# A decoder trunk on eight cores: layer 0's row norms through DRAM from tile 2 on, and a reordered first block

## The chip, the cores and the metric

One Trainium2 chip, all 8 cores. Each core computes one eighth of the tokens, with the same program and no exchange between cores. The metric is the device time of the slowest core in microseconds. Inside a core five engines work side by side, each through its own list of instructions in order: PE (TensorE, matmuls), ACT (ScalarE), DVE (VectorE), POOL (GpSimd) and SP (SyncE, which here only issues transfers). They wait for each other and for transfers through semaphores.

## The reference, cut to what matters

```python
D_MODEL = 1024; BATCH = 4; SEQ = 8192; DEPTH = 2

def rmsnorm(x, g):
    y = x * lax.rsqrt(jnp.mean(x * x, axis=-1, keepdims=True) + 1e-6)
    return y * g

def even_layer(h, w_in, conv_w, pool_w, pool_scale, w_out):      # layer 0
    xa, gb, gc, za, xp, zp = split(h @ w_in)                     # 1024 -> 6 x 512
    ya = short_gated_conv(xa, gb, gc, conv_w) * silu(za)         # gb * conv3(gc * xa)
    yb = multiscale_pool(xp, pool_w, pool_scale) * silu(zp)      # windows 2, 4, 8, 16
    return concat([ya, yb]) @ w_out

def odd_layer(h, w_in, ln_g, ln_b, w_s, b_s, w_out):             # layer 1
    u, v, z = split(h @ w_in)                                    # 1024 -> 3 x 1024
    v = layernorm(v, ln_g, ln_b)
    sv = einsum('hts,bnshc->bnthc', tril(w_s), chunks_of_128(v)) + b_s
    return (u * sv * silu(z)) @ w_out

for i in range(DEPTH):
    h = rmsnorm(x, pre_norm[i])
    x = x + rmsnorm(layer_i(h), post_norm[i])
```

What matters here is the `rmsnorm` in front of layer 0: every row of x is scaled by its own inverse norm, which needs the sum of squares over the row's 1024 elements.

## The kernel before, in words

A core has 4096 rows. They are worked in tiles of T = 512 rows (four row tiles of 128, here called units 0 to 3), NT = 8 tiles in each layer. Block k of the kernel is tile k of layer 0 for k = 0 to 7 and tile k - 8 of layer 1 for k = 8 to 15. The order of all work is written out by hand: `_order` (from L30) returns one list ORDER of steps (kind, k, j), and every engine's program runs through this one list and takes from each step what is its own. So the place of a step in ORDER is its place in the queue of each engine that has a part in it, of SP's too. In block k, p is the tile before and n the tile after.

The steps, by kind:

- `ldp` (k, u): SP loads row tile u of tile k into one of six ring buffers. From tile 2 (NPE = 2) on, it comes in four transfers of 128 KB that permute it: a partition holds 256-element pieces of four different rows. A ring buffer is free for the next load once its last user is done (`ring_free`, L356 on): ACT's `pre` for an `ldp`; the store and the square `sqn` for an `ldr`.
- `sq`, `ssum`, `var`: the sums of squares. For tiles 0 and 1 ACT squares a whole row tile with an accumulated sum (L648) and POOL adds eps and takes the power -0.5 (L1005, L1010). From tile 2 on ACT squares four 256-element pieces (L643), PE adds them over partitions with an fp32 matrix `blk` (`ssum`, L562), DVE adds eps (L767) and POOL takes the power (L1010).
- `pre`: ACT multiplies the row tile by its inverse norms into a bf16 buffer xs (L674 in four pieces from tile 2 on, L682 for tiles 0 and 1; in tile 0 DVE does half, L773).
- `tr`: the transpose into hT. Tiles 0 and 1 go through PE (L528) and are evicted by DVE (L805). From tile 2 on DVE transposes (L785), and `gm` (L790) scales hT by the gains of the norm; PE's first chunk of the next block waits for it.
- `A` (k, j), j = 0 to 3: PE makes four chunks xa, gc, za, gb (eight matmuls of 128x512 each, L484) into banks of psG; ACT evicts xa and za, DVE multiplies gc and gb; POOL makes the first term of the convolution (L1026).
- `conv`: DVE's two other terms (L831, L834) and POOL's product into yT (L1034).
- `B` (k, j): two chunks xp and zp; ACT evicts both, DVE makes the pooling from xp (L851 to L876).
- `fold` (j): in block 0 alone, PE multiplies a pooling matrix into the weights (L572) and ACT evicts it (L688).
- `out` (p, u): PE's output projection of the tile before, into psO (L620). ACT sums its squares (L751), `pvar` is DVE's eps (L952) and POOL's power (L1049), `pst` is DVE's scaling out of psO (L976) and POOL's addition to the row tile that `ldr` loaded (L1055). The next `out` waits for DVE's part.
- `st`: SP stores the row tile. `sqn` (called `own` and `end` in `_order`): ACT squares it once more (L659) for layer 1's norm; `rn` is POOL's power (L1015, L1020), `rst` SP's 2 KB store of it to DRAM, and `rld` SP's four loads of it, permuted, in layer 1 (L387).
- The constants of layer 1: behind `ldp` (2, 3) SP issues the loads of wst, wsn and cterm (L419 to L422); DVE works on them in blocks 2 (`mask`, `rsum`) and 3 (`cterm`, L924).

psG has six banks that the chunks take in turn, so a chunk waits for the eviction of the one six places before it. In a block of layer 0 from k = 2 on PE runs A0, B0, out 0, A1, out 1, B1, A2, out 2, B2, A3, out 3, B3; block 1 has another order for out 1 and B1's neighbours, as the printed list shows. In block 0, SP waits for the second quarter of Wout0 before it loads gpo (L414), and everything that it issues for block 1 stands behind that.

## Time and profile before

| what | value |
|---|---|
| median of 3 runs | 937.21 us |
| lowest, highest of them | 936.96, 1050.46 us |
| profiled execution, its own time | 936.67 us |
| its span (first to last instruction, slowest core) | 935.1 us |
| spans of the 8 cores | 932.8 to 935.1 us |
| busy: PE, DVE, ACT, POOL | 98%, 62%, 44%, 44% of the span |
| granted TensorE clock, mean of a core | 0.994 to 0.999 of 2.4 GHz |
| moved by DMA | 122.12 MB, 131 GB/s on average |

The profiled execution is one run of the program on all cores; times in its rows are counted from the first instruction of the slowest core. Busy time is the time in which an engine had an instruction running. Matmuls are pipelined: sixteen 128x512 matmuls of 379 ns each take 3.45 us, 0.216 us apart.

### The profile page before, as it was taken

The numbers are of one execution on the slowest core, as the hardware profiler recorded it, in microseconds if no ns is written. First come the engines' busy times: TensorE is split into PE (matmuls) and PEld (weight loads), VectorE is DVE, ScalarE is ACT, GpSimd is POOL, SyncE is SP. The second block draws the span as 40 slices with busy tenths as digits, with TensorE's granted clock in tenths as the row PEclk, the third lists the DMA queues.
The fourth block names the chain that finished last, engine by engine and source line by source line (L and its number), as shares of the span: only waits on it lengthen the run. The fifth ranks groups of instructions, "written<-read, shape, count | busy, mean of one in ns | idle before, by whom it ended". The sixth has DMA issues, their size and how long they took to land.

```text
span 935.1 us, 15990 instructions; the slowest of 8 cores (932.8 to 935.1 us)
## 1 busy us (share of the span) xinstructions
PE 918.0 (98%) x4634; PEld 431.6 (46%) x4634; DVE 582.1 (62%) x977; ACT 407.4 (44%) x911; POOL 409.9 (44%) x376
## 2 busy tenths in 40 slices
PE   6999999999999999999999999999999999999997
PEld 3554444444444444444444444444444444444443
DVE  3575687968868686786845455464554644655435
ACT  4263655564564545534345343334324243243312
POOL 5333436553553544435544453443534434444442
PEclk9999999999999999999999999999999999999999
DMA  8998333745666242435979525233332334231142
GB/s 179 175 209 244 113 114 113 136 128 148 109 152 163 91 136 91 136 99 131 219 185 186 153 97 129 86 118 114 116 110 111 116 91 152 77 134 46 66 139 113
DMA packets 65382, 122.12 MB, mean 131 GB/s; under 512 B 13440, under 2 KB 42368, under 8 KB 65296
## 3 DMA queue, kind: packets, MB, share of 16 engines
q1 hardware_dynamic: 59968, 104.18, 37.9%
q0 software_dynamic: 5328, 16.91, 11.8%
q8 instruction: 40, 0.66, 0.3%
q14 instruction: 46, 0.38, 0.2%
HBM read 104.39 MB, written 33.57 MB: 148 GB/s over the span
## 4 chain that ended last, share of the span: by engine, by line
PE 89%; DMA 4%; ACT 2%; issue 2%; DVE 1%; POOL 1%; DVEq 0%; SPq 0%; POOLq 0%; ACTq 0%
PE psG L484 53%; PE psO L620 22%; PE psG L585 12%; DMA ring<-x 2%; DMA Win<-win 2%; PE psG L598 2%; PE psG L620 1%; DVE tmpw L851 1%; ACT xs L674 1%; POOL small L1010 1%; ACT xs L648 0%; DVE hT L785 0%; ACT xs L682 0%; ACT Win L688 0%; ACT tmpo L751 0%
## 5 line engine op out<-in xcount | busy, mean ns | idle before, releaser
L484 PE MATMUL psG<-hT,Win 128*128 128x512 bf16 (+1 forms) x2592 | 570.1, 376 | 1.4 <-DMA Win<-win 1.2
L484 PEld LDWEIGHTS psG<-hT,Win 128*128 128x128 bf16 x2592 | 250.7, 98 | 285.3 <-issue 5.1
L1055 POOL TENSOR_TENSOR ring<-ring,tmpo 128x1024 f32<-128x1024 f32 x60 | 146.3, 2438 | 81.6 <-DVE tmpo L976 80.0
L751 ACT ACTIVATE tmpo<-psO 128x1024 f32<-128x1024 f32 x60 | 61.4, 1023 | 147.6 <-PE psO L620 147.6
L1049 POOL TENSOR_TENSOR small<-small 128x1 f32<-128x1 f32 x64 | 42.4, 662 | 172.9 <-DVE small L952 165.2
L620 PE MATMUL psO<-Wout,yT 128*128 128x512 bf16 x512 | 115.7, 379 | 0.0
L585 PE MATMUL psG<-Wv,hT 128*128 128x512 bf16 x512 | 113.1, 379 | 0.1
L620 PE MATMUL psO<-Win,yT 128*128 128x512 bf16 x464 | 104.9, 379 | 0.0
L724 ACT ACTIVATE vbuf<-psG,small 128x512 bf16<-128x512 f32 x64 | 46.3, 774 | 127.0 <-DVE small L889 127.0
L1044 POOL TENSOR_TENSOR yT<-tmpa,tmps 128x512 bf16<-128x512 f32 x64 | 80.7, 1270 | 41.1 <-DVE tmps L895 40.7
L674 ACT ACTIVATE xs<-ring,small 128x256 bf16<-128x256 f32 x224 | 93.4, 498 | 3.5 <-POOL small L1010 3.5
L976 DVE SCALAR_TENSOR_TENSOR tmpo<-psO,small,gpo_sb 128x1024 f32<-128x1024 f32 x60 | 76.6, 1277 | 16.6 <-POOL small L1049 16.6
L952 DVE TENSOR_SCALAR small<-small 128x1 f32<-128x1 f32 x63 | 9.6, 153 | 122.0 <-ACT tmpo L751 120.0
L733 ACT ACTIVATE tmps<-psG 128x512 f32<-128x512 f32 x64 | 38.1, 597 | 101.1 <-PE psG L484 98.0
L895 DVE TENSOR_TENSOR tmps<-psG,tmps 128x512 f32<-128x512 f32 x64 | 44.0, 688 | 59.8 <-PE psG L484 55.9
L585 PEld LDWEIGHTS psG<-Wv,hT 128*128 128x128 bf16 x512 | 50.1, 98 | 60.7 <-issue 2.2
L620 PEld LDWEIGHTS psO<-Wout,yT 128*128 128x128 bf16 x512 | 50.1, 99 | 59.3
L620 PEld LDWEIGHTS psO<-Win,yT 128*128 128x128 bf16 x464 | 45.4, 98 | 54.8
L785 DVE STREAM_TRANSPOSE hT<-xs 128x1024 bf16<-128x1024 bf16 x56 | 68.6, 1233 | 1.7 <-ACT xs L674 1.7
L1026 POOL TENSOR_SCALAR tmpc<-hbuf,cstA 128x512 f32<-128x512 f32 x32 | 22.1, 691 | 93.1 <-DVE hbuf L820 74.9
L1034 POOL TENSOR_TENSOR yT<-tmpc,tmps 128x512 bf16<-128x512 f32 x32 | 41.8, 1307 | 29.5 <-DVE tmpc L834 28.8
L904 DVE SCALAR_TENSOR_TENSOR tmpa<-psG,cstA,cterm 128x512 f32<-128x512 f32 x64 | 46.9, 742 | 9.5 <-POOL yT L1044 9.5
(92 smaller groups left out, 756.5 us busy)
## 6 DMA issues: line engine op xcount, KB each, us to landing
ring<-x SPq DMA_DIRECT2D x72, 512.0 KB, 5.7
...
```

The source lines that it names most:

```text
L484: i = e.matmul(out=dst, lhsT=Win[:, slot, dk, :], rhs=rhs[:, dk, :], start=(dk == 0), stop=(dk == 7))
L585: i = e.matmul(out=bank(s, part), lhsT=hT[par(k)][:, dk, j * 128:(j + 1) * 128], rhs=Wv[:, dk, eh * 512:(eh + 1) * 512], start=(dk == 0), ...
L620: i = e.matmul(out=pso(k, j)[:, eh * 512:(eh + 1) * 512], lhsT=yT[par(k)][:, ck, j * 128:(j + 1) * 128], rhs=Wout[l][:, ck, eh * 512:(eh + ...
L674: i = e.activation(out=xi.rearrange("p (c g i) -> p c g i", c=8, g=4)[:, :, g, :], in_=row("ldp", k, j)[:, g * 256:(g + 1) * 256].rearrang ...
L724: e.activation(out=vbuf[:, j, eh * 512:(eh + 1) * 512], in_=bank(("V", k, j), f"v{eh}"), func=AF.Identity, bias=c_ln(k, j, 16, 17), scale= ...
L751: e.activation(out=tmpo[nOut[s] % 2][:, :], in_=pso(k, j), func=AF.Square, scale=RD, accum_out=c_pss(k, j)).then_inc(a_po, 1)
L785: e.transpose(out=hT[par(k)][:, :, j * 128:(j + 1) * 128], in_=xs[(nXs["pre", k, j] - 1) % 4].rearrange("p (c t) -> p c t", c=8)).then_inc ...
L895: e.tensor_tensor(out=tmph[b][:, :], in0=bank(s, "u"), in1=tmph[b][:, :], op=ALU.mult).then_inc(d_uz, 1)
L904: e.scalar_tensor_tensor(out=tmpv[b][:, :].rearrange("p (c t) -> p c t", c=4), in0=bank(s, "s").rearrange("p (c t) -> p c t", c=4), scalar ...
L976: e.scalar_tensor_tensor(out=tmpo[n % 2][:, :], in0=pso(k, j), scalar=c_pr(k, j), in1=gpo[:, l, :], op0=ALU.mult, op1=ALU.mult).then_inc(d ...
L1044: e.tensor_tensor(out=yT[par(k)][:, j, :], in0=tmpv[n % 2][:, :], in1=tmph[n % 2][:, :], op=ALU.mult).then_inc(g_yh, 1)
L1055: e.tensor_tensor(out=x_in[:, :], in0=x_in[:, :], in1=tmpo[n % 2][:, :], op=ALU.add).then_inc(g_add, 1)
```

## The change

For tiles 2 to 7 of layer 0 the steps `sq`, `ssum` and `var` are gone. In their place, for tile m = k + 2 in block k (for tiles 2 and 3 both in block 1):

- `ldn` (m, u): SP loads the row tile a second time, as it lies (one transfer of 512 KB), into half of vbuf (`nat`). There are two such buffers; units 0 and 2 share one, 1 and 3 the other.
- `sqx` (m, u): ACT squares it whole, in place, with the sum in one column.
- `rx` (m): POOL adds eps and takes the power for all four units.
- `xst` (m): SP stores the 128x4 norms to DRAM (xn, 2 KB). `xld` (m): SP waits for that store and loads them permuted in four small transfers into the columns that `pre` reads.

`sqn` now writes its squares to a buffer of its own (junk) and waits for the `sqn` just before. PE's `fold` 0 comes before the fourth chunk of A(0,1); tile 1's transposes 2 and 3 come before the second chunk of B(0,3), 0 and 1 before B(-1,3); POOL makes half of tile 1's normalisation, and ACT the other half. DVE's `var` and PE's `ssum` with its matrix and bank are gone.

```diff
         def nxt(*kinds):
-            return [] if last else [(kind, n, i) for kind, i in kinds
-                                    if n < NT or kind not in ("sq", "ssum", "var")]
+            return [] if last else [(kind, n, i) for kind, i in kinds]
+
+        def ahead(*kinds, m=k + 2):
+            return [(kind, m, i) for kind, i in kinds] if NPE < m < NT else []
...
-            st += [("sq", 1, 1), ("var", 1, 1), ("fold", 0, 2), ("pre", 1, 0), ("pre", 1, 1)]
-            st += [("A", 0, 3), ("sq", 1, 2), ("var", 1, 2), ("A", -1, 3), ("tr", 1, 0), ("tr", 1, 1), ("B", -1, 2)]
-            st += [("sq", 1, 3), ("var", 1, 3), ("pre", 1, 2), ("fold", 0, 3), ("pre", 1, 3), ("conv", 0, 3), ("B", 0, 2), ("tr", 1, 2)]
-            st += [("tr", 1, 3), ("late", 0, 2), ("B", -1, 3), ("B", 0, 3)]
+            st += [("fold", 0, 2), ("sq", 1, 1), ("var", 1, 1), ("A", 0, 3), ("pre", 1, 0), ("sq", 1, 2), ("var", 1, 2)]
+            st += [("A", -1, 3), ("pre", 1, 1), ("B", -1, 2), ("fold", 0, 3), ("sq", 1, 3), ("var", 1, 3), ("pre", 1, 2)]
+            st += [("B", 0, 2), ("pre", 1, 3), ("conv", 0, 3), ("tr", 1, 0), ("tr", 1, 1), ("tr", 1, 2), ("tr", 1, 3)]
+            st += [("late", 0, 2), ("B", -1, 3), ("B", 0, 3)]
         elif k == 1:
 
-            st += head
-            st += [("A", k, 0), ("B", k, 0), ("out", p, 0), ("pvar", p, 0), ("conv", k, 0), ("pst", p, 0)] + mid1
-            st += [("A", k, 1)] + nxt(("sq", 0), ("sq", 1)) + [("conv", k, 1), ("out", p, 1), ("pvar", p, 1)] + own(0)
-            st += [("pst", p, 1)] + mid2 + [("B", k, 1)] + nxt(("ssum", 0), ("var", 0), ("sq", 2))
-            st += [("A", k, 2)] + nxt(("sq", 3), ("pre", 0), ("pre", 1)) + [("out", p, 2), ("pvar", p, 2)] + own(1) + [("conv", k, 2)]
-            st += [("pst", p, 2)] + mid3 + nxt(("tr", 0)) + [("B", k, 2)] + nxt(("ssum", 1), ("var", 1), ("tr", 1))
-            st += [("A", k, 3)] + nxt(("pre", 2), ("pre", 3), ("tr", 2), ("tr", 3), ("gm", 0))
-            st += [("out", p, 3), ("pvar", p, 3), ("conv", k, 3)] + own(2) + [("pst", p, 3), ("B", k, 3)]
+            st += [("ldn", n, 0), ("ldn", n, 1)] + head
+            st += [("A", k, 0), ("sqx", n, 0), ("sqx", n, 1), ("ldn", n, 2), ("ldn", n, 3)]
+            st += [("B", k, 0), ("out", p, 0), ("pvar", p, 0), ("conv", k, 0), ("pst", p, 0)] + mid1
+            st += [("A", k, 1), ("sqx", n, 2), ("sqx", n, 3), ("conv", k, 1), ("out", p, 1), ("pvar", p, 1), ("rx", n, 0)] + own(0)
+            st += [("xst", n, 0), ("xld", n, 0), ("pst", p, 1)] + ahead(("ldn", 0), ("ldn", 1)) + mid2 + [("B", k, 1)]
+            st += [("A", k, 2)] + ahead(("sqx", 0)) + nxt(("pre", 0), ("pre", 1)) + [("out", p, 2), ("pvar", p, 2)] + own(1)
+            st += ahead(("sqx", 1)) + [("conv", k, 2), ("pst", p, 2)] + mid3 + ahead(("ldn", 2), ("ldn", 3)) + nxt(("tr", 0))
+            st += [("B", k, 2)] + nxt(("tr", 1)) + [("A", k, 3)] + nxt(("pre", 2), ("pre", 3), ("tr", 2), ("tr", 3), ("gm", 0))
+            st += ahead(("sqx", 2), ("sqx", 3)) + [("out", p, 3), ("pvar", p, 3), ("conv", k, 3)] + ahead(("rx", 0), ("xst", 0)) + own(2) + [("pst", p, 3), ("B", k, 3)]
         elif layer_of(k) == 0:
-            st += head
-            st += [("A", k, 0)] + nxt(("sq", 0), ("sq", 1))
-            st += [("B", k, 0)] + prv(("out", 0)) + end + nxt(("ssum", 0), ("var", 0)) + prv(("pvar", 0)) + [("conv", k, 0)]
-            st += prv(("pst", 0)) + mid1
+            st += ahead(("xld", 0), m=n) + ahead(("ldn", 0), ("ldn", 1)) + head
+            st += [("A", k, 0)] + ahead(("sqx", 0), ("sqx", 1))
+            st += [("B", k, 0)] + prv(("out", 0)) + end + prv(("pvar", 0)) + [("conv", k, 0)]
+            st += prv(("pst", 0)) + mid1 + ahead(("ldn", 2), ("ldn", 3))
             st += [("A", k, 1)] + nxt(("pre", 0), ("pre", 1)) + [("conv", k, 1)]
-            st += prv(("out", 1), ("pvar", 1)) + own(0) + done[0:1] + nxt(("sq", 2)) + prv(("pst", 1)) + mid2 + done[1:]
+            st += prv(("out", 1), ("pvar", 1)) + own(0) + done[0:1] + ahead(("sqx", 2)) + prv(("pst", 1)) + mid2 + done[1:]
             if k == 2:
                 st += [("mask", 2, 0)]
             if k == NT - 1:
                 st += [("wuz", k, h) for h in range(3)]
-            st += [("B", k, 1)] + nxt(("sq", 3), ("tr", 0))
-            st += [("A", k, 2)] + nxt(("ssum", 1), ("var", 1), ("tr", 1))
+            st += [("B", k, 1)] + ahead(("sqx", 3)) + nxt(("tr", 0))
+            st += [("A", k, 2)] + nxt(("tr", 1))
             st += prv(("out", 2), ("pvar", 2)) + own(1) + [("conv", k, 2)] + [("rsum", 2, 0)] * (k == 2) + [("cterm", 3, 0)] * (k == 3)
-            st += prv(("pst", 2)) + mid3 + nxt(("pre", 2), ("pre", 3)) + [("B", k, 2)]
+            st += ahead(("rx", 0)) + prv(("pst", 2)) + mid3 + ahead(("xst", 0)) + nxt(("pre", 2), ("pre", 3)) + [("B", k, 2)]
...
+        nat = lambda u: vbuf[:, 2 * (u % 2):2 * (u % 2) + 2, :].rearrange("p t e -> p (t e)").bitcast(F32)
+        c_xss = lambda k, u: small[:, 370 + par(k) * 8 + u:371 + par(k) * 8 + u]
+        c_xr = lambda k: small[:, 374 + par(k) * 8:378 + par(k) * 8]
...
+                if kind == "ldn":
+                    if k == NPE and u < 2:
+                        e.wait_ge(p_tr, nTr["tr", -1, 0])
+                        e.wait_ge(s_ident, 1)
+                    else:
+                        e.wait_ge(a_sqx, nSqx["sqx", k, u - 2] if u > 1 else nSqx["sqx", k - 1, u + 2])
+                    e.dma_start(out=nat(u), in_=x_d[k * T + u * 128:k * T + u * 128 + 128, :]).then_inc(s_nat[u % 2], 16)
+                if kind == "xst":
+                    e.wait_ge(g_xr, nRx["rx", k, 0])
+                    e.dma_start(out=xn_d[k, :, :], in_=c_xr(k)).then_inc(s_xst[par(k)], 16)
+                if kind == "xld":
+                    e.wait_ge(s_xst[par(k)], 16 * (k // 2))
+                    if k < 2 * NPE:
+                        e.wait_ge(a_xs, max(nPre["pre", k - 2, 3], nPre["pre", -1, 0]))
+                        e.wait_ge(d_xs, max(nPre[q] for q in nPre if q[1] < 1))
+                        e.wait_ge(g_xs, 4)
+                    else:
+                        e.wait_ge(a_xs, nPre["pre", k - 2, 3])
+                    for a in range(4):
+                        e.dma_start(out=c_r(k, 0, 16)[32 * a:32 * a + 32, :].rearrange("j (g u) -> j g u", g=4),
+                                    in_=xn_d[k, :, :].rearrange("(g j) u -> j g u", j=32)
+                                    ).then_inc(s_xld[par(k)], 16)
...
+                        if s == ("B", 0, 3) and i == 1:
+                            transposes(1, 2)
+                            transposes(1, 3)
+                        if s == ("A", 0, 1) and i == 3:
+                            fold(0)
...
+                elif kind == "sqx":
+
+                    e.wait_ge(s_nat[j % 2], 16 * ((k - NPE) * 2 + j // 2 + 1))
+                    if k >= NPE + 2:
+                        e.wait_ge(g_xr, nRx["rx", k - 2, 0])
+                    e.activation(out=nat(j), in_=nat(j), func=AF.Square, scale=RD,
+                                 accum_out=c_xss(k, j)).then_inc(a_sqx, 1)
...
+                elif kind == "rx":
+                    xss = small[:, 370 + par(k) * 8:374 + par(k) * 8]
+                    e.wait_ge(a_sqx, nSqx["sqx", k, 3])
+                    e.tensor_scalar(out=xss, in0=xss, scalar1=EPS, scalar2=0.0, op0=ALU.add,
+                                    op1=ALU.add).then_inc(g_xeps, 1)
+                    e.wait_ge(g_xeps, nRx[s])
+                    if k >= NPE + 2:
+                        e.wait_ge(s_xst[par(k)], 16 * (k // 2 - 1))
+                    e.tensor_tensor(out=c_xr(k), in0=xss, in1=neghalf(4), op=ALU.pow).then_inc(g_xr, 1)
...
+                elif kind == "pre" and k == 1:
+                    xi = xs[(nXs["pre", k, j] - 1) % 4]
+                    e.wait_ge(g_r, nVar["var", k, j])
+                    e.tensor_scalar(out=xi.rearrange("p (c a i) -> p a c i", c=8, a=4)[:, 2:4],
+                                    in0=row("ldp", k, j).rearrange("p (a c i) -> p a c i", a=4, c=8)[:, 2:4],
+                                    scalar1=c_r(k, j, j + 1), scalar2=0.0, op0=ALU.mult, op1=ALU.add).then_inc(g_xs, 1)
+                    if j == 1:
+                        conv_first(("A", 0, 3))
```

## Rows read from the trace of the kernel before

**Rows 1.** The page: busy time, share of the span and instructions of PE.

```profile
PE 918.0 (98%) x4634; PEld 431.6 (46%) x4634; DVE 582.1 (62%) x977; ACT 407.4 (44%) x911; POOL 409.9 (44%) x376
```

**Rows 2.** Timeline of PE, first block (start, us, work, [idle before <-releaser]).

```profile
34.18 0.35 PE L484 MATMUL psG<-hTh,Win 128*128 128x16 bf16 x8 [0.31 <-ACT Win L688]
...
64.33 0.61 PE L528 MATMUL psG<-identb,xs 128*128 128x128 bf16 x8 [1.24 <-ACT xs L682]
```

**Rows 3.** Groups of instructions by form: one on POOL (busy, mean ns, idle before).

```profile
L1026 POOL TENSOR_SCALAR tmpc<-hbuf,cstA 128x512 f32<-128x512 f32 x32 | 22.1, 691 | 93.1 <-DVE hbuf L820 74.9 <-DVE hbuf L810 17.9 <-issue 0.2
```

**Rows 4.** Timeline of PE, blocks 1 and 2.

```profile
96.06 0.28 PE L562 MATMUL psG<-small,cst_sb 128*128 128x8 f32 x2
96.20 7.07 PE L484 MATMUL psG<-hT,Win 128*128 128x512 bf16 x32
...
124.33 10.85 PE L484 MATMUL psG<-hT,Win 128*128 128x512 bf16 x48 [0.21 <-DVE hT L790]
...
145.51 3.62 PE L620 MATMUL psO<-Wout,yT 128*128 128x512 bf16 x16
```

**Rows 5.** Timeline of ACT, block 1.

```profile
87.74 0.60 ACT L704 ACTIVATE tmps<-psG 128x512 f32<-128x512 f32 x1 [2.86 <-PE psG L484]
...
104.12 3.30 ACT L674 ACTIVATE xs<-ring,small 128x256 bf16<-128x256 f32 x8 [0.25 <-POOL small L1010]
...
108.32 1.04 ACT L659 ACTIVATE vbuf<-ring 128x1024 bf16<-128x1024 f32 x1
...
122.28 1.00 ACT L751 ACTIVATE tmpo<-psO 128x1024 f32<-128x1024 f32 x1
```

**Rows 6.** Timeline of SP's queue.

```profile
66.11 0.33 SPq L415 DMA_DIRECT2D gpo_sb<-gpo  x1
...
124.87 7.38 SPq L436 DMA_DIRECT2D x<-ring  x2
...
207.67 0.35 SPq L403 DMA_DIRECT2D ring<-x  x1
...
407.68 2.18 SPq L387 DMA_DIRECT2D small<-rn  x4
```

**Rows 7.** The load of cterm issued at 78.84: time to landing.

```profile
DMA to landing us min/median/max: 11.6/11.6/11.6
```

**Rows 8.** Window 70:90 (busy us, count by engine; PEclk; DMA share; GB/s).

```profile
70.00:90.00 20.00, 20.00 (x94) 9.02 (x93) 12.29 (x22) 6.37 (x17) 5.98 (x5) 1.00 1.00 262
```

**Rows 9.** Timeline of POOL, block 2.

```profile
150.79 0.55 POOL L1049 TENSOR_TENSOR small<-small 128x1 f32<-128x1 f32 x1 [0.74 <-DVE small L952]
...
151.82 1.04 POOL L1020 TENSOR_TENSOR small<-small 128x4 f32<-128x4 f32 x1
```

**Rows 10.** The 512 KB store issued at 89.4: time to landing.

```profile
DMA to landing us min/median/max: 2.6/2.6/2.6
```

**Rows 11.** The 2 KB store of norms issued at 227.6: time to landing.

```profile
DMA to landing us min/median/max: 8.1/8.1/8.1
```

**Rows 12.** The 512 KB load issued at 95.1: time to landing.

```profile
DMA to landing us min/median/max: 3.5/3.5/3.5
```

**Rows 13.** Timeline of DVE, blocks 1, 2 and 3.

```profile
112.64 2.00 DVE L851 TENSOR_TENSOR tmpw<-xpbuf 128x514 f32<-128x514 f32 x1
...
118.82 0.68 DVE L824 TENSOR_TENSOR tmps<-psG,tmps 128x512 f32<-128x512 f32 x1
...
134.65 0.71 DVE L851 TENSOR_TENSOR tmpw<-xpbuf 128x526 f32<-128x526 f32 x1 [0.21 <-ACT xpbuf L712]
...
142.29 1.28 DVE L976 SCALAR_TENSOR_TENSOR tmpo<-psO,small,gpo_sb 128x1024 f32<-128x1024 f32 x1 [0.43 <-POOL small L1049]
...
219.97 0.15 DVE L952 TENSOR_SCALAR small<-small 128x1 f32<-128x1 f32 x1 [1.79 <-ACT tmpo L751]
...
222.09 3.20 DVE L924 SCALAR_TENSOR_TENSOR cterm<-Wv,cstA,cterm 128x128 f32<-128x128 f32 x8
```

**Rows 14.** Chain of waits in order of time, around the start of block 4.

```profile
232.41 14.09 PE psG L484 x64
```

More of the change, by code:

```diff
@@ L20 @@
 NA = 112
-NA2 = 256
+NA2 = 128
 RING = 6
@@ L372, in _ @@
                 kind, k, u = s
+                if kind == "ldn":
[20 more added lines that the diff above has]
+                                    ).then_inc(s_xld[par(k)], 16)
+                if kind == "rst":
+                    e.wait_ge(g_rn, nRn["rn", k, 0])
+                    e.dma_start(out=rn_d[k, :, :], in_=c_nr(k)).then_inc(s_rst[par(k)], 16)
+                if kind == "rld":
+                    e.wait_ge(s_rst[par(k)], 16 * ((k - NT) // 2 + 1))
+                    e.wait_ge(a_xs, nPre["pre", k - 2, 3])
+                    for a in range(4):
+                        e.dma_start(out=c_r(k, 0, 16)[32 * a:32 * a + 32, :].rearrange("j (g u) -> j g u", g=4),
+                                    in_=rn_d[k - NT, :, :].rearrange("(g j) u -> j g u", j=32)
+                                    ).then_inc(s_rld[par(k)], 16)
                 if kind == "spread":
@@ L503, in rows_ready, with transposes, fold @@
                     e.wait_ge(d_hT, nHT["tr", 0, 3])
+            def transposes(k, j):
+                s = ("tr", k, j)
+                rows = HAL if k < 0 else 128
+                xi = xs[(nXs["pre", k, j] - 1) % 4]
+                dst = bank(s, "t").bitcast(BF16)
+                e.wait_ge(a_xs, nPre["pre", k, j])
+                if k < 1:
+                    e.wait_ge(d_xs, nPre["pre", k, j])
+                else:
+                    e.wait_ge(g_xs, j + 1)
+                bank_free(s, "t")
+                for dk in range(8):
+                    i = e.transpose(out=dst[:, dk * 128:dk * 128 + rows], in_=xi[0:rows, dk * 128:(dk + 1) * 128],
+                                    identity=identb[0:rows, 0:rows])
+                i.then_inc(p_tr, 1)
+            def fold(j):
+                e.wait_ge(s_plw, 16)
+                e.wait_ge(s_wxp[j], 16)
+                for dk in range(8):
+                    part = f"f{dk // 4}"
+                    if dk % 4 == 0:
+                        bank_free(("fold", 0, j), part)
+                    i = e.matmul(out=bank(("fold", 0, j), part)[:, dk % 4 * 128:dk % 4 * 128 + 128],
+                                 lhsT=wxp[:, j, dk * 128:(dk + 1) * 128], rhs=plw[:, j, :], start=True, stop=True)
+                    if dk % 4 == 3:
+                        i.then_inc(p_fold, 1)
             def warm(n):
@@ L519, in _ @@
                         e.wait_ge(s_ident, 1)
[L520 to L530 removed]
+                    if k < 1 or j < 2:
+                        transposes(k, j)
                     if k == 0 and j == 3:
@@ L721, in _ @@
                     elif j == 0:
-                        e.wait_ge(a_sqn, nSqn["sqn", NT - 2, 2])
+                        e.wait_ge(a_sqx, nSqx["sqx", NT - 1, 3])
                     for eh in range(2):
```

180 lines of the change are left out of this document (66 added, 114 removed).

## The prediction

> **What bounds the kernel now.** I read the page first, then the timeline of PE, the windows, the chain of waits, and last the timelines of SP, ACT, DVE and POOL over the blocks that the change touches. PE is busy 918.0 us, 98% of the span [rows 1]; after the first 65 us its timeline has almost no gap. So another engine costs time only where it makes PE wait, and what PE loses is never got back. The profiled execution took 936.67 us, 1.6 over its span; the median of the runs is 937.2, so 0.5 is added to a sum made against the profile. 2% of this kernel (about what a measurement of it can tell from no change) is 18.7 us.
>
> **The first block.** fold 0 goes one chunk earlier, so its evictions are ready and PE's 0.31 us wait at 34.18 goes. The transposes of tile 1 move back by a chunk and more, to where the normalised rows are ready, since POOL takes half of each normalisation from ACT: the 1.24 us before tr(1,3) goes [rows 2]. Against it, the last two transposes now stand one chunk (1.73 us) before block 1, and DVE has to evict both in that time: I put 0.4 us late. POOL carries four halves of 0.7 us (its own 128x512 scaling by a scalar takes 691 ns) [rows 3]. I take 1.3 us gained; ends 0 (POOL or DVE late) and 2.0 (neither).
>
> **What is removed later.** For tiles 2 to 7 there were 24 times four squares on ACT, 12 sums over partitions on PE, and 12 adds on DVE and powers on POOL behind them. On the path lies PE's part alone: the sum starts at 96.06, the next chunk at 96.20 [rows 4], 12 x 0.14 = 1.7 us. The rest lies beside PE, but for one place: PE waits 0.21 us at 124.33 for tile 2's scaling [rows 4].
>
> **What is added.** 24 loads of 512 KB (ldn), 24 whole-row squares (sqx) on ACT, six small stores (xst) and six quartets of small loads (xld). All transfers are issued by SP, which takes its list in order. ACT's own work falls: a square of a whole row is 1.04 us until the next instruction [rows 5], and the reads of three more sums go. The cost is in waits. I follow them in absolute times of this profile, because the wait that starts them, SP's for the weights, does not depend on PE.
>
> *Tile 2's loads.* SP goes on at 66.1 [rows 6]. What it now issues until 79.8 ends with cterm, landing 11.6 us after 78.84, at 90.4 [rows 7]. The core moves 262 GB/s in the 20 us before that, with all DMA engines busy [rows 8]. ldn(2,0) and ldn(2,1) go ahead of these, 1.05 MB, 4.0 us at that rate: cterm lands at 94.4. ldn(2,2) and ldn(2,3), issued right behind it, land at 96.4 and 98.4. ACT, after evicting A(1,1) at 87 (88.3 before [rows 5], less the 1.3), stands at sqx(2,2), with out(0,1), B(1,1) and A(1,2) behind it, and ends sqx(2,3) at E = 98.4 + 1.3 = 99.7. Bounds: E = 96 if the two extra loads slip in for nothing, 102 if the store at 89.4 and the others go between.
>
> *Its round trip.* rx stands on POOL behind pvar(0,1), so behind ACT's 1.2 us for out(0,1); POOL's three steps of this kind take 2.07 us (150.79 to 152.86) [rows 9]: xst is issued at E + 3.7. No row shows a 2 KB store from an idle queue. The 512 KB store at 89.4 landed in 2.6 us, the 2 KB one at 227.6, right behind eight loads, in 8.1 [rows 10, 11]. SP has here stood waiting with an empty queue, so I take 2.6, and keep 8.1 as the other end. SP waits for that landing before the four issues of xld (2.2 us, as at 407.68) [rows 6], and ldn(3,0) stands behind them; a 512 KB load from an idle queue lands in 3.5 us [rows 12]. 2.6 + 2.4 + 3.5 = 8.5: ldn(3,0) is there at E + 12.2.
>
> The Trainium skill (DMA: Bandwidth & Descriptors, the section on the anatomy of one DMA) gives about 2.0 us as the fixed cost of any transfer, mostly the receipt of the write; the trace's 2.6 for a store agrees with it, and by 2.0 each round trip would be 0.6 us shorter. Its rules for kernel authors say to issue early and wait late, which speaks against this order: SP waits for xst at once.
>
> *Tile 2 to block 2.* ACT stands at sqx(3,0), in front of pre(2,0), until E + 13.4. Behind it are two pre (3.3 us the pair), out(0,2), sqn, sqx(3,1), B(1,2), A(1,3) at some 1.1 each, and two pre again: 12.2 us [rows 5]. pre(2,3) ends at P = E + 25.6 = 125.3; before, the next instruction starts at 122.3. DVE is later still: its B(1,2) starts at E + 20.8, is 6.9 us from the end of A(1,3) (112.64 to 119.50) [rows 13], and then come two transposes and the first scaling, 2.7 us. Block 2 starts at P + 4.8 = 130.1, not 124.3.
>
> *Block 2.* In SP's list ldp(3,1), which waits for pre(2,3), stands before st(0,2), and that before ldn(3,2) and ldn(3,3). Before, st(0,2) went out at 124.87, 2.6 us after pre(2,3) [rows 6]. So these two are issued at P + 2.8 and land at P + 6.8 and P + 8.3, behind quarter loads and a store. ACT stands at sqx(3,2) and ends sqx(3,3) at P + 9.6; then out(0,3), and on POOL conv(1,3) and rx: xst(3) goes at P + 15.7. The round trip of 8.5 brings ldn(4,0) to P + 24.2 and ldn(4,1) to P + 25.7. ACT stands at sqx(4,0) in front of B(2,0), evicting it at P + 27.6. From there DVE's chain B(2,0), conv, pst(1,0) took 8.9 us, 0.8 of it idle (134.65 to 143.57) [rows 13], and out(1,1) waits for pst(1,0): it starts at P + 35.8 = 161.1. Before it started at 145.5 [rows 4]: 15.6 us later.
>
> *Later blocks.* A block is 55.9 us (124.3 to 236.1 for two) [rows 4, 14]. xst goes out some 49 us into it, behind eight loads as the store at 227.6 does, and xld and ldn(m,0) wait for it across the border; ACT's two squares are then over at 10.7 us instead of 9.0, and out(p,1) has 1.9 us of room (143.57 to 145.51). I put 0.5 us for all of them, at most 4. ldn(m,2) follows ldr(p,2), issued at 207.67 [rows 6], which itself waits for the square just ahead of sqx(m,2) on ACT. It lands 4.6 us later; ACT stands 5.5 us and DVE's B(k,1) starts 5.1 us late. In block 3 DVE has 1.8 us of idle at 219.97 [rows 13] and 0.4 behind it to make that good, and PE already waits there 0.28 us for it (14.09 against 64 x 0.2158) [rows 14]: 2.8 us lost. Blocks 2, 4 and 5 have not the 3.2 us of cterm on DVE (at 222.09) [rows 13], and take the delay: 0.
>
> **Sum.** +15.6 to out(1,1), which holds the first block's gain and three of the twelve sums; nine sums, -1.3; block 3, +2.8; the borders, +0.5: +17.6. 936.7 + 17.6 + 0.5 = 955 us. With E at 96, landings 0.5 us faster and a quiet block 3 it is 947; with E at 102 and stores that take 5 us, 964.
>
> **Rivals.** *All loads in time* (faster). Its place is ACT's queue at sqx(2,2) and sqx(3,2): if the rows are there when ACT comes, no wait is added and the gains stand alone: 1.3 + 1.7 + 0.2 = 3.2 us, 934. It decides from ldn(2,3) landing by 88 and ldn(3,3) by P + 1. For it: DMA has room after 90. Against it: the full windows [rows 8] and SP's wait for pre(2,3) before ldn(3,2). Chance 0.16.
>
> *Only the second stall.* If tile 2's loads land early, P is 118.1 (A(1,3) evicted by 114.8 and one pair of pre), out(1,1) starts at 153.9, 8.4 late; with the rest 947.5. SP's order alone is enough for it. Chance 0.12.
>
> *The third load's wait counts in every block.* If DVE's idle time lies elsewhere than behind B(k,1), blocks 2 to 5 pay 5.1 us each instead of 2.8 once: 955 + 17.6 = 973. For it: ACT is in front of everything DVE does; against it: block 3 is the only one where hT was late before. Chance 0.10.
>
> **Chances.** The forecast 0.62, from 947 to 964. Some four tenths of it and the last rival lie beyond 956: slower by over 2% 0.36. All that leaves PE's path is under 4 us, so faster by over 2% 0.01. The range 940 to 968 leaves out the faster rival, the slowest one, and the forecast's tail.
>
> **What would show it.** In the new profile: no sum over partitions on PE; block 1 starting near 67; ACT idle up to 12 us before sqx(2,2), released by a DMA into vbuf; SP idle at xld for the landing of xn; PE idle before block 2 by 5 us or more, before out(1,1) by some 9, and before block 4 by 3. The forecast is wrong if ldn(2,3) lands before 90, if SP issues ldn(4,0) before 140, or if ACT's waits at sqx leave PE's timeline whole.

## The result and the profile after

The kernel after takes 991.8 us (median of 4 runs) against 937.1 us: 1.059 times, interval 1.0577 to 1.0602. The prediction was 955 us, 940 to 968: the sign was right, the size was not. The profiled execution has a span of 991.6 us. In some executions the cores of one die show a lower clock and take longer; such executions are left out, and where nearly all were so (e13, e14, e15 below), the median span of the other die's cores is compared instead.

The page, with PE's share down from 98% to 93% [rows 1], and the kernel's work on PE hardly changed:

```profile
PE 926.8 (93%) x4610; PEld 430.0 (43%) x4610; DVE 577.8 (58%) x965; ACT 392.5 (40%) x767; POOL 403.7 (41%) x380
```

So the time went into PE's idle time. PE's timeline from 60 us on, in pieces (start, us, work, [idle before <- what ended it]):

```profile
66.29 10.52 PE L511 MATMUL psG<-hT,Win 128*128 128x512 bf16 x48 [0.44 <-DVE hT L836]
...
123.79 5.05 PE L655 MATMUL psO<-Wout,yT 128*128 128x512 bf16 x16 [6.18 <-POOL yT L1085]
...
133.74 7.39 PE L511 MATMUL psG<-hT,Win 128*128 128x512 bf16 x32 [1.44 <-DVE hT L821]
...
169.83 5.92 PE L655 MATMUL psO<-Wout,yT 128*128 128x512 bf16 x16 [12.99 <-POOL yT L1085]
...
245.41 5.68 PE L655 MATMUL psO<-Wout,yT 128*128 128x512 bf16 x16 [17.69 <-POOL yT L1085]
...
326.57 5.34 PE L511 MATMUL psG<-hT,Win 128*128 128x512 bf16 x24 [2.66 <-ACT xpbuf L748]
```

Three places hold most of it: out(0,3) at 123.79, out(1,1) at 169.83 (145.51 before [rows 4]) and out(2,1) at 245.41. `POOL yT L1085` is only the last semaphore the profile names. In the kernel `out` waits for DVE's `pst` of the unit before (L1007). DVE's timeline before out(2,1) has it at the end of a stretch that began when ACT evicted xp at last:

```profile
237.36 0.71 DVE L882 TENSOR_TENSOR tmpw<-xpbuf 128x526 f32<-128x526 f32 x1 [20.61 <-ACT xpbuf L748]
...
243.77 1.28 DVE L1007 SCALAR_TENSOR_TENSOR tmpo<-psO,small,gpo_sb 128x1024 f32<-128x1024 f32 x1
```

ACT's timeline says why it was late (the lines of `sqx`, L681):

```profile
97.10 1.06 ACT L681 ACTIVATE vbuf<-vbuf 128x1024 f32<-128x1024 f32 x1 [10.91 <-DMA vbuf<-x]
...
99.32 0.19 ACT L681 ACTIVATION_READ_ACCUMULATOR vbuf<-vbuf 128x1 f32 x1
...
114.50 1.06 ACT L681 ACTIVATE vbuf<-vbuf 128x1024 f32<-128x1024 f32 x1 [11.00 <-DMA vbuf<-x]
...
158.63 1.06 ACT L681 ACTIVATE vbuf<-vbuf 128x1024 f32<-128x1024 f32 x1 [15.40 <-DMA vbuf<-x]
...
234.23 1.06 ACT L681 ACTIVATE vbuf<-vbuf 128x1024 f32<-128x1024 f32 x1 [21.30 <-DMA vbuf<-x]
```

and SP's queue says why the loads are late:

```profile
103.06 0.33 SPq L390 DMA_DIRECT2D xn<-small  x1
107.18 1.74 SPq L400 DMA_DIRECT2D small<-xn  x4
109.03 0.84 SPq L387 DMA_DIRECT2D vbuf<-x  x2
...
200.66 0.38 SPq L390 DMA_DIRECT2D xn<-small  x1
201.13 0.75 SPq L415 DMA_DIRECT2D rsum<-rsum_sb  x1
225.05 0.33 SPq L418 DMA_DIRECT2D Wv<-rsum  x1
225.53 1.74 SPq L400 DMA_DIRECT2D small<-xn  x4
227.37 0.84 SPq L387 DMA_DIRECT2D vbuf<-x  x2
```

The first group is the stall that was forecast: SP waits 4.1 us for `xst` and only then issues `xld` and the next `ldn`. The second was not: between 201 and 225 SP stands at step `spread`: it stores layer 1's row sums (1024 elements of 4 bytes, transposed on the way), waits until they have landed, and loads them back. In the kernel before it stood there for 19 us, with nothing urgent behind it:

```profile
173.70 0.39 SPq L375 DMA_DIRECT2D rsum<-rsum_sb  x1
193.23 0.33 SPq L378 DMA_DIRECT2D Wv<-rsum  x1
```

Now `xld(4)` and `ldn(5,0)` stand behind it.

A smaller thing: the sixteen matmuls of `out` behind each long wait take 5.05, 5.92 and 5.68 us instead of 3.62. The windows show the clock there (columns as in [rows 8]):

```profile
140.00:160.00 20.00, 15.27 (x70) 6.37 (x67) 6.42 (x11) 4.48 (x11) 7.51 (x6) 1.00 0.20 73
160.00:180.00 20.00, 10.17 (x37) 4.19 (x38) 11.93 (x20) 10.38 (x22) 8.75 (x9) 0.66 0.42 116
```

PE was idle for 12.99 us, and the granted clock is 0.66 of 2.4 GHz over this window, a mixture of 1.2 and 2.4. The three groups together cost 5.8 us (16.65 - 3 x 3.62).

### The profile page after: what moved, and what is told of

Read it like the earlier page. It is cut to its first block, busy times and chain, and to the rows that moved or that the text cites. A ratio compares the mean times of both kernels' runs of the same rounds, so it can differ in the third digit from the quotient of the medians.

```text
span 991.6 us, 15911 instructions; the slowest of 8 cores (980.5 to 991.6 us)
## 1 busy us (share of the span) xinstructions
PE 926.8 (93%) x4610; PEld 430.0 (43%) x4610; DVE 577.8 (58%) x965; ACT 392.5 (40%) x767; POOL 403.7 (41%) x380
## 3 DMA queue, kind: packets, MB, share of 16 engines
q1 hardware_dynamic: 67744, 116.76, 40.3%
## 4 chain that ended last, share of the span: by engine, by line
PE 67%; DMA 14%; DVE 5%; issue 4%; SPq 3%; POOL 3%; ACT 2%; DVEq 0%; ACTq 0%; POOLq 0%
PE psG L511 37%; PE psO L655 17%; PE psG L620 11%; DMA vbuf<-x 6%; DMA rsum<-rsum_sb 2%; DMA Wout<-wout 2%; DVE tmpw L882 2%; DMA xn<-small 2%; SPq L436 2%; PE psG L633 1%; PE psG L655 1%; POOL yT L1085 1%; DMA x<-ring 1%; DMA Win<-win 1%; DVE tmpc L862 1%
## 5 line engine op out<-in xcount | busy, mean ns | idle before, releaser
L655 PE MATMUL psO<-Wout,yT 128*128 128x512 bf16 x512 | 121.5, 392 | 43.0 <-POOL yT L1085 39.8
L787 ACT ACTIVATE tmpo<-psO 128x1024 f32<-128x1024 f32 x60 | 61.4, 1024 | 134.5 <-PE psO L655 134.5
L1007 DVE SCALAR_TENSOR_TENSOR tmpo<-psO,small,gpo_sb 128x1024 f32<-128x1024 f32 x60 | 76.6, 1276 | 15.4 <-POOL small L1100 15.4
L882 DVE TENSOR_TENSOR tmpw<-xpbuf 128x526 f32<-128x526 f32 (+3 forms) x32 | 27.1, 848 | 80.8 <-ACT xpbuf L748 80.7
L681 ACT ACTIVATE vbuf<-vbuf 128x1024 f32<-128x1024 f32 x24 | 25.4, 1056 | 111.2 <-DMA vbuf<-x 110.8
## 6 DMA issues: line engine op xcount, KB each, us to landing
Win<-win POOLq DMA_DIRECT2D x8, 512.0 KB, 12.2
Wout<-wout POOLq DMA_DIRECT2D x4, 512.0 KB, 23.8
```

Source lines behind the costliest of these rows:

```text
L655: i = e.matmul(out=pso(k, j)[:, eh * 512:(eh + 1) * 512], lhsT=yT[par(k)][:, ck, j * 128:(j + 1) * 128], rhs=Wout[l][:, ck, eh * 512:(eh + ...
L787: e.activation(out=tmpo[nOut[s] % 2][:, :], in_=pso(k, j), func=AF.Square, scale=RD, accum_out=c_pss(k, j)).then_inc(a_po, 1)
L882: e.tensor_tensor(out=dst[:, lo:hi], in0=src[:, lo:hi], in1=src[:, lo - ws:hi - ws], op=ALU.add).then_inc(d_sum, 1)
L1007: e.scalar_tensor_tensor(out=tmpo[n % 2][:, :], in0=pso(k, j), scalar=c_pr(k, j), in1=gpo[:, l, :], op0=ALU.mult, op1=ALU.mult).then_inc(d ...
```

## The experiments

Two questions: is it the loads' place in SP's list or the traffic itself, and what does the row sums' store do? The expectations call the first answer the theory of order or of the queue, the second that of contention, of the engines or of the bytes. Ratios are to the kernel before, run on the same chip, with their intervals behind them.

**e1: split `spread`.** The store stays at its place; SP's wait for it and the load back move to block 3, behind `ldn(5,3)`, as a step `spread2`.

```diff
                 if kind == "spread":
                     e.wait_ge(s_rows, 1)
                     e.dma_start(out=rsum_d.rearrange("h t -> t h"), ...)
+                if kind == "spread2":
                     e.wait_ge(s_masked, 2)
                     e.wait_ge(s_rout, 16)
```

> The changed kernel with the step spread cut in two: SP issues the store of the row sums where it did, and waits for it and loads it back only in block 3, behind ldn(5,2) and ldn(5,3). Order theory (each loss is a wait of ACT at sqx that comes from the place of ldn in SP's list, and the added bytes cost nothing): the 17.7 us of PE's idle before out(2,1), the 2.1 us of slow matmuls behind it and a part of what block 4 loses go, so 992 - 22 = 970 us, 966 to 974. Contention theory (the 12.6 MB of added loads make every transfer late wherever it is issued): ldn(5,0) is late all the same, 985 us or more.

Measured: 991.3 us, ratio 1.0568 (1.0547 to 1.0589). A miss for the theory of SP's wait: nothing moved. SP's queue in that run:

```profile
202.14 0.38 SPq L390 DMA_DIRECT2D xn<-small  x1
202.62 0.79 SPq L415 DMA_DIRECT2D rsum<-rsum_sb  x1
220.21 1.96 SPq L400 DMA_DIRECT2D small<-xn  x4
```

SP no longer waits for the row sums, but `xst(4)`, 2 KB and issued ahead of them, now takes 18 us to land.

**e6: the same, with the store on ACT's queue.**

```diff
-  SP:  if kind == "spread": ... e.dma_start(out=rsum_d.rearrange("h t -> t h"), ...)
+  ACT: if kind == "spread": ... e.dma_start(out=rsum_d.rearrange("h t -> t h"), ...)
```

> As e1, but ACT instead of SP issues the store of the row sums. Queue theory (the row sums, 1024 elements of 4 bytes, hold what stands behind them in the same queue, here ldn(5,0) and ldn(5,1), wherever SP's own waits are): on another queue they hold nothing of SP's, PE's 18 us before out(2,1) go and the slow matmuls behind, 991 - 21 = 970 us. Engine theory (they keep the 16 DMA engines themselves busy, 0.82 of the time at 76 GB/s in the changed kernel): ldn(5,0) shares with them and is late as before, 985 to 991 us.

Measured: 984.2 us, 1.0505 (1.049 to 1.052). Again `xst(4)` at 197.81 lands 19.4 us later, and PE's wait before out(2,1) stays at 17.6. Other cores of this run tell more. On cores 0, 5 and 6 `xst(4)` had landed within 8 us, about when ACT issued the row sums, and SP went on; but then `ldn(5,0)` and `ldn(5,1)`, on SP's queue, took 15.4 to 25.5 us to land (5.9 to 9.9 on the same cores of e12 below), and PE still waited 12.4 to 17.3. Core 0's:

```profile
199.01 0.40 ACTq L667 DMA_DIRECT2D rsum<-rsum_sb  x1
201.52 0.85 SPq L387 DMA_DIRECT2D vbuf<-x  x2
DMA to landing us min/median/max: 17.4/21.5/25.5
```

So most of it is not the queue: the small elements hold up transfers of the other queue too. The 7 us gained against e1 fit the queue's theory, but are far from its 21.

**e12: the row sums stored as they lie.** The kernel after with this edit alone: 128 pieces of 32 bytes; the broadcast load brings them back in that order, and `cterm` reads them with a stride, so the result stays the same.

```diff
-  e.dma_start(out=rsum_d.rearrange("h t -> t h"), in_=rsum[:, :], ...)
+  e.dma_start(out=rsum_d.rearrange("h t -> (h t)").rearrange("(p g) -> p g", g=8), in_=rsum[:, :])
...
-  in0=wm[:, h * 128:(h + 1) * 128]
+  in0=wm.rearrange("p (t g) -> p g t", g=8)[:, h, :]
```

> The kernel after with one edit alone: the row sums stored as they lie (128 pieces of 32 bytes), cterm reading them with a stride. Theory of the small elements: ldn(5,0), xst(4) and xld(4) behind the store are no longer held up by it, PE's 17.7 us before out(2,1) falls to 5 us or less and some 2 us of slow matmuls go: 974 us (970 to 978). If the loss of block 3 is SP's order as in block 2, the time stays at 985 to 992.

Measured: 974.1 us, 1.0394 (1.0379 to 1.041), as expected: 17.8 us by one access pattern. In PE's timeline out(2,1)'s wait is 5.45 instead of 17.69, which gives 12.2; another 6.0 come from the small waits of blocks 3 to 5, and the slow matmuls behind out(2,1), which were expected to go, did not (6.57 us). SP's queue shows the store over in 9 us instead of 24:

```profile
197.66 0.71 SPq L415 DMA_DIRECT2D rsum<-rsum_sb  x1
206.92 0.32 SPq L418 DMA_DIRECT2D Wv<-rsum  x1
```

The Trainium skill (DMA: Bandwidth & Descriptors, the rules for kernel authors) says that a strided last dimension becomes one descriptor per element and should be rearranged. The runs agree: SP's queue has 66848 packets in e12 and 67744 in the kernel after, 896 fewer, which is 1024 less 128. And they give the price: 1024 elements landed in 23.8 us and 128 pieces in 9.2.

**e2, e3, e4: SP's list.** e2 puts `ldn(m,0)` and `ldn(m,1)` ahead of `xld` in the blocks from 2 on. e3 does that in block 1 too, puts `ldn(m,2)`, `ldn(m,3)` ahead of `st(p,0)`, `ldr(p,2)`, and has e1's split. e4 adds the loads of wst, wsn and cterm behind `ldn(2,3)`.

```diff
-            st += ahead(("xld", 0), m=n) + ahead(("ldn", 0), ("ldn", 1)) + head
+            st += ahead(("ldn", 0), ("ldn", 1)) + ahead(("xld", 0), m=n) + head
...
-            st += prv(("pst", 0)) + mid1 + ahead(("ldn", 2), ("ldn", 3))
+            st += prv(("pst", 0)) + ahead(("ldn", 2), ("ldn", 3)) + mid1 + [("spread2", 3, 0)] * (k == 3)
```

> The changed kernel with ldn(m,0) and ldn(m,1) ahead of xld in the blocks from 2 on, spread left whole. Order theory: block 2's wait before out(1,1), 13 us, loses the round trip of xst(3) and xld(3), some 8 us, and with it the slow matmuls behind it, 2 us; block 3 keeps its loss, since ldn(5,0) still stands behind spread; blocks 4 and 5 lose 2 to 3 us less. 992 - 12 = 980 us, 976 to 984. Contention theory: 990 us or more.

> Both of the above; also ldn(m,2) and ldn(m,3) ahead of st(p,0) and ldr(p,2), and in block 1 ldn(3,0), ldn(3,1) ahead of xst(2) and ldn(3,2), ldn(3,3) ahead of ldp(3,0). The same work and the same bytes as the changed kernel. Order theory: what stays is the wait at sqx(2,2) for loads that stand behind those of the constants of layer 1, and what pre(2,0) loses by it, 5 to 9 us in blocks 1 and 2; 940 us, 936 to 946. Contention theory: 955 us or more, with PE idle in blocks 3 to 5.

> As the one before, with the loads of wst, wsn and cterm behind ldn(2,3) instead of ahead of it. Order theory: ldn(2,3) lands by 93 and PE waits for nothing in block 1 but a few us at most; 935 us, 932 to 939, which is the time before less the 1.7 us of the sums and the 2 us of the first block, give or take the wait that stays. Contention theory: as the one before, within 2 us.

Measured: e2 990.1 us (1.0566, 1.054 to 1.0593), e3 974.0 (1.0383, 1.0357 to 1.041), e4 970.4 (1.035, 1.0333 to 1.0368). All three miss the numbers of the order theory by far, and e2 and e3 lie where contention was to put them (990 or more, 955 or more). In e2 out(1,1)'s wait fell from 12.99 to 9.76, but out(2,1)'s rose to 20.16. The order is a cause (e4, with the same bytes, is 21 us under the kernel after), but as long as the row sums' store is there, it takes most of what the order gives: in e4 the two `ldn` behind it stood 13.58 us at their issue.

**e7: e4, with the row sums' store in the middle of block 3**, behind `ldn(5,3)`, and the load back, `cterm` and `wv` in block 4.

> As e4, but the store of the row sums goes out in the middle of block 3, behind ldn(5,2), ldn(5,3) and ldr(2,2), and its load back, cterm and the loads of Wv move on a block. Queue and engine theory alike: nothing urgent stands behind it; PE's 16.3 us and the 1.5 us of slow matmuls go: 970 - 18 = 952 us, 949 to 956. If the loss of block 3 had to do with the work of the block (DVE's rsum and cterm) and not with this store, 965 or more.

Measured: 957.9 us, 1.0222 (1.0197 to 1.0247), 12.5 under e4 and 2 over the range. PE's wait before out(2,1) is gone; one of 4.04 before out(3,1), a block later, has come.

**e8: `ldn` on ACT's queue.** The kernel after; ACT issues the 24 loads at the same places of the order. SP keeps the rest.

```diff
-  SP:  if kind == "ldn": ... e.dma_start(out=nat(u), in_=x_d[...]).then_inc(s_nat[u % 2], 16)
+  ACT: if kind == "ldn": ... e.dma_start(out=nat(j), in_=x_d[...]).then_inc(s_nat[j % 2], 16)
```

> The changed kernel with the 24 natural loads issued by ACT, on its own queue, at the same places of the list; SP's list is else the same. Queue theory (each stall is a load that stands behind others in SP's list or queue): the loads come 3 to 5 us after ACT asks, which is 2 us after its squares have freed the buffer in block 1 (one or two short waits stay there), and xld(4) behind the row sums is some 4 us late for pre(4,0); 950 us, 943 to 958. Engine theory: block 3 keeps its 18 us, 965 to 975 us. Theory of the added bytes: 985 or more.

Measured: 956.2 us, 1.0209 (1.0194 to 1.0223): within its range: 35.6 us from a queue of its own. The Trainium skill (DMA: Bandwidth & Descriptors, the rules for kernel authors) says that spreading transfers over the queues brings no bandwidth, since all share the same 16 DMA engines, and saves issue time alone. No run here measures the bandwidth; but a queue is also an order, and getting `ldn` out from behind all that SP waits for (`xst`, `spread`, the ring buffers) is worth 35.6 us. Whether SP's waits alone did it, or also the transfers ahead of `ldn` in SP's queue, this run does not separate. What is left is one large wait, before out(2,1), 15.15 us. ACT's issue of `ldn(5,0)` and `ldn(5,1)` in e8, and PE's timeline there:

```profile
184.23 0.82 ACTq L666 DMA_DIRECT2D vbuf<-x  x2
...
219.88 6.41 PE L648 MATMUL psO<-Wout,yT 128*128 128x512 bf16 x16 [15.15 <-POOL yT L1085]
```

`ldn(5,0)`, on ACT's queue since 184.23, is not there before 204: 19.9 us. The row sums of SP's queue are under way from 176.84 to 193.99, and their load back and SP's next loads behind them. e9 below, with the row sums in larger pieces and all else the same, has the same load there in 11.2 us.

**e9, e10: both mended.** e9 is e8 with e12's edit. e10 also has SP wait for `ldn(2,3)` before the loads of wst, wsn and cterm.

> The kernel after, with tile 2 to 7's ldn issued by ACT on its own queue (as in the run of 956 us) and the row sums stored as they lie, 128 pieces of 32 bytes instead of 1024 of 4 bytes; cterm reads them with a stride, so the result is the same. Theory of the small elements: what was left in that run, PE's wait of 15.2 us before out(2,1) and some 3 us of slow matmuls behind it, goes: 938 us (936 to 942), and the store lands in under 5 us. If it is the place of the transfer or its round trip that counts, and not its 1024 elements, PE still waits there and the time stays at 950 to 957.

> The kernel before it in this call, and SP waits for ldn(2,3) before it issues the loads of wst, wsn and cterm. If block 1's remaining wait (PE 5.4 us before out(0,1)) comes from these constants' share of the DMA engines, it falls to 3 us or less and the time to 935 (933 to 938), level with the kernel before or 1 to 2 us under it. If it comes from the ldp of tile 2, which go on at the same time, nothing changes: 938.

Measured: e9 944.0 us, 1.008 (1.0067 to 1.0094); e10 944.3, 1.0087 (1.0069 to 1.0106). In e9 the wait before out(2,1) fell from 15.15 to 4.47 and 12.3 us were gained; 6 us more than expected are left. e10 brought nothing: out(0,1)'s wait went from 4.44 to 3.70, and 2.61 came before block 2.

**e5: the first block alone**, on the kernel before.

> The kernel before with the changes of the first block alone: fold 0 a chunk earlier, tile 1's transposes later, POOL's half of tile 1's normalisation. Both theories: block 1 starts 1.3 to 2.1 us earlier, and nothing behind it changes; 937.7 - 1.7 = 936 us, ratio 0.998. If POOL's four halves were late, 938 or more.

Measured: 935.4 us, 0.9987 (0.9978 to 0.9996). Block 1 starts at 66.64 instead of 68.4, and 1.4 us are gained in the time. PE's timelines of the kernel before (its first 16 matmuls, 3.45 us, still belong to block 0) and of e5:

```profile
64.98 13.97 PE L484 MATMUL psG<-hT,Win 128*128 128x512 bf16 x64
...
66.64 10.52 PE L486 MATMUL psG<-hT,Win 128*128 128x512 bf16 x47 [0.43 <-DVE hT L822]
```

**e11, e14, e15, e17: the bytes alone.** e5 with 24 more loads of 512 KB that nobody reads (12.6 MB). Before each added load SP waits for the one before. In e11 the row sums are stored as in the kernel before; in e14 they are stored as they lie, and the loads stand where SP does not have to wait long. e15 is e14 without the loads, e17 is e14 once more.

```diff
+                if kind == "more":
+                    n = (k - 2) * 4 + u
+                    if n > 0:
+                        e.wait_ge(s_more, 16 * n)
+                    e.dma_start(out=spare[:, :], in_=x_d[...]).then_inc(s_more, 16)
```

> The kernel before with the reordered first block, and 24 more loads of 512 KB (units 0 to 3 of tiles 2 to 7) into a spare buffer that nobody reads, one behind each group of stores and loads of blocks 1 to 6; nothing else of the change. If the bytes are paid for beside PE: 935.4 as without them, at most 937. If 12.6 MB more take their share of the memory or of the DMA engines from what PE waits for: 945 to 960.

> The kernel before with the reordered first block, the row sums stored as they lie, and the same 24 more loads of 512 KB that nobody reads, placed so that SP never stands long at one (behind the head and the three groups of stores of blocks 1 to 6). If the 8 us of the run of the bytes alone came from the row sums' store and SP's waits: 935.5 (935 to 937). If from the bytes: 940 to 944 again.

> The kernel before with the reordered first block and the row sums stored as they lie, without the loads: the base of the two runs beside it. Nothing waited for the row sums on PE's path in the kernel before: 935.4 (935 to 936), as with the first block alone.

> The kernel of e14 once more, since one die was disturbed in all runs of that call. In the four cores of the other die it stood at 934.3 us (median span) against 934.5 of e15, the same kernel without the loads. If the 12.6 MB cost nothing: 935.5 us (935 to 936.5), ratio to before 0.998 to 1.000. If they cost: 940 or more.

Measured: e11 1.0072 (1.0057 to 1.0087), some 7 us, with one wait of 4.99 on PE at 218, where SP issued the row sums 11 us later than before and eight `ldp` stood behind them. That is outside both of its ranges. e14 and e15: 933.8 against 933.7 us, by those median spans (the 934.3 and 934.5 in e17's expectation are those of one profiled execution each). e17: 937.5 us, 0.9996 (0.9987 to 1.0005). The page of e17 shows that the bytes were moved (122.12 MB in the kernel before):

```profile
DMA packets 67942, 134.70 MB, mean 144 GB/s; under 512 B 12928, under 2 KB 41856, under 8 KB 67856
```

So 12.6 MB in loads that hold up nothing cost 0.1 us by e14 and e15, and 0.8 by e17's ratio against e5's 0.9987, where the two intervals leave room for 2. What e11 lost was not the bytes; e14 changed the loads' places and the row sums at once, so the shares of the two are not known.

**e13, e16, e18: the place in ACT's queue.** In e9 ACT stands at `sqx(m,0)` in front of B(k,0)'s evictions, so DVE starts B(k,0) 5 us late, and out(p,1) waits for DVE. e13 moves these squares behind out(p,0)'s, and block 1's second pair to just before `rx`; e16 moves block 1's two pairs ahead of out(0,0)'s and out(0,1)'s squares; e18 adds that SP issues `xst(2)`, `xld(2)` ahead of `ldr(0,2)` (which is `mid1[1:]` in block 1), and the constants of layer 1 behind `xld(2)`. The first lines below are e13's, the last ones e18's.

```diff
-            st += [("A", k, 0)] + ahead(("sqx", 0), ("sqx", 1))
-            st += [("B", k, 0)] + prv(("out", 0)) + end + ...
+            st += [("A", k, 0)]
+            st += [("B", k, 0)] + prv(("out", 0)) + ahead(("sqx", 0), ("sqx", 1)) + end + ...
...
-            st += [("xst", n, 0), ("xld", n, 0), ("pst", p, 1)] + ...
+            st += [("xst", n, 0), ("xld", n, 0)] + mid1[1:] + [("pst", p, 1)] + ...
```

> The kernel with ldn on ACT's queue and the row sums stored as they lie (944 us), with ACT's sqx(m,0) and sqx(m,1) moved from before B(k,0) to behind out(p,0)'s square, and in block 1 sqx(2,2) and sqx(2,3) from behind A(1,1) to just before rx. Theory of the queue's place: PE's last two waits (4.4 us before out(0,1), 4.5 us before out(2,1)) are DVE's, which starts B(k,0)'s sums 5 us late because ACT stood at sqx in front of B(k,0)'s eviction; both go and the slow matmuls behind them: 934 us (932 to 936), up to 0.4% under the kernel before. If the 12.6 MB themselves slow what PE waits for, the waits come back at another place: 940 to 944.

> The kernel of e13 with block 1's squares moved once more: sqx(2,0) and sqx(2,1) right behind B(1,0)'s evictions, sqx(2,2) and sqx(2,3) before out(0,1)'s square. In e13's undisturbed cores PE waited 3 to 5.7 us before out(0,3) and 1.2 us before block 2, since xst left at 98.6 and pre(2,0) began at 109.7. Now ldn(2,2) is issued some 4 us earlier and xst near 94: both waits go and nothing new appears: 933 to 935 us, level with the kernel before or 0.3% under it. If the round trip is still late, or out(0,1) is: 937 to 940. If the bytes themselves cost: 940 or more.

> The kernel of e16, and in block 1 SP issues xst(2) and xld(2) ahead of ldr(0,2), and the loads of wst, wsn and cterm behind xld(2). In e16 xst(2) left at 105.8, directly behind ldr(0,2) at 105.4, which stands until the store of unit 0 has landed, while ACT's last square for it had ended at 96.4; PE then waited 5.4 to 6.0 us before out(0,3) and 1.6 before block 2. Now xst leaves near 98 and pre(2,0) starts at 105 or before: these waits go, 934 us (933 to 937), within 0.4% of the kernel before. If the round trip itself is what is slow (xst takes 6 us to land and xld as long), PE waits 3 us or more there: 940 and up.

Measured: e13 939.2 us (median span as for e14, 5.5 over e15's): the two waits of e9 are gone, and one of 3 to 5.7 us before out(0,3) has come. PE is there earlier, but tile 2's norms are not: `xst(2)` goes out at 98.1 (99.6 in e9) and takes 6.7 us to land (3.9 in e9). e16: 945.7 us, 1.0085 (1.0073 to 1.0097), a miss; the wait before out(0,3) is 6.03. SP's queue of e16 points to the cause:

```profile
92.70 0.33 SPq L458 DMA_DIRECT2D x<-ring  x1
105.40 0.33 SPq L425 DMA_DIRECT2D ring<-x  x1
105.82 0.38 SPq L383 DMA_DIRECT2D xn<-small  x1
111.75 2.99 SPq L393 DMA_DIRECT2D small<-xn  x4
```

`ldr(0,2)` waits for its ring buffer, that is for the store of 92.70 to land, and `xst(2)` waits behind it, though tile 2's last square had ended at 96.5. e18, where it goes first:

```profile
91.54 0.34 SPq L458 DMA_DIRECT2D x<-ring  x1
98.17 0.34 SPq L383 DMA_DIRECT2D xn<-small  x1
101.59 1.74 SPq L393 DMA_DIRECT2D small<-xn  x4
```

e18: 939.6 us (935.5 in the profiled execution), 1.0019 (1.0006 to 1.0031), over its range of 933 to 937. The waits went; whether by `xst`'s place or by the later constants is not separated. In the profiled execution PE has no wait over 0.45 us left from block 1 on in six of the eight cores, and one of 1.66 and of 0.99 before block 2 in two; the spans are 931.2 to 933.9. That is its best execution. Over the ten that its ratio rests on, the median core takes 933.1 us against 935.1 of the kernel before, but the slowest core 937.1 against 936.1 (medians), and the metric is the slowest. So the change done with all its places mended is within 0.3% of the kernel before and not ahead of it, nor of e5. Why one core or two fall behind was not followed further.

## Why the prediction was wrong

By its own steps:

- *The first block*: 1.3 us forecast, 1.4 measured (e5); block 1 started at 66.3 in the profile after, forecast 67.1.
- *Tile 2's loads*: E forecast 99.7, and `sqx(2,3)` ends at 99.5. `xst` forecast at E + 3.7, measured 103.06, E + 3.6. ACT idle before `sqx(2,2)`: 10.9 us, forecast up to 12.
- *Its round trip*: undersized. SP went on 4.1 us after the store's issue (2.6 assumed, from a 512 KB store on an empty queue), and `ldn(3,0)` 5.4 (3.5 assumed). P forecast 125.3, measured 127.1; block 2 started at 133.7 (130.1). The place on PE was partly wrong: a wait of 5 us or more was forecast before block 2, and 6.2 us came before out(0,3), 1.4 before block 2. The Trainium skill's 2.0 us (DMA: Bandwidth & Descriptors, the anatomy of one DMA), which the prediction takes for any transfer and sees borne out by its 2.6, is there the constant of a fit on transfers that GpSimd issues, with the bytes' share added to it; a 512 KB store from SP is no test of it. The store that the step is about, 2 KB of norms with the core's DMA engines near idle, is tile 3's: it landed in 1.8 to 3.3 us in five other runs (e9, e8, e12, e1, e6) and in 5.0 in the kernel after, where the engines were busy for 2% of that time. Why it varies so is open.
- *Block 2*: `xst(3)` at P + 18.9 (forecast P + 15.7), 5.2 us until SP went on, `ldn(4,0)` landed in 5.5: out(1,1) at 169.8 instead of 161.1. Mechanism and place are right (+24.3 us there, +15.6 forecast); the size is off by 8.7, by landings 1 to 3 us longer each time around: `ldn(3,2)` took 7.0 us instead of 4.0, for one. The slow matmuls at out(0,3) are not in it, as ACT stood at `sqx(3,2)` until 136.85, long after out(0,3) was done.
- *Later blocks*: here the prediction failed. "I put 0.5 us for all of them, at most 4" for the borders, and +2.8 in block 3, less 1.3 for nine sums, made +2.0 behind out(1,1). It was +32.2 (56.5 in span less 24.3). PE's timeline has 31.7 us of losses there, from which the sums' 1.3 come off: 17.7 before out(2,1), 4.4 in slow matmuls there and at out(1,1), a term the sum did not have, and 9.6 in six waits of 0.7 to 2.7 us in blocks 3 to 5; the rest are smaller pieces. The step overlooked is SP's `spread` at the end of block 2, which stands between `xst(4)` and `xld(4)`. SP's waits of the kernel before had it as 19.0 us in one piece. It is not a matter of a size: the walk through SP's list looked at the steps that the diff moves, and not at an old one that they now stand behind. e12 puts 17.8 us on its small elements; of the rest a part is the same round trip, since in e12 SP still waits 9.2 us there and PE 5.45 before out(2,1). Block 4's border was forecast at 3 us and came at 1.7.
- *The rivals*: neither faster one was near. The slow rival, "the third load's wait counts in every block", had 973 by DVE's lateness in blocks 2 to 5, and was 19 us short; behind B(k,1) PE waited at most 2.7 us in any of them, not 5.1. e12's 974 is near its number, but with the largest waits in blocks 1 to 3, so that agreement says nothing for it.

Where the 55 us went, by the ratios of edits put one on another (times 937): 18 to the row sums' small elements (1.059 to 1.0394, e12), 29 to `ldn` standing in SP's queue (to 1.008, e9), 6 to places in ACT's queue and in SP's (to 1.0019, e18), and 2 are left, of which the bytes may be a part. The split between the first two hangs on the order of the edits: with `ldn` moved first (e8) the queue has 36 and the small elements 12.
